# Last expert step's weights in two halves, last loads in order of use, one product moved behind another

## The edit

In the last expert step the gate/up weights come in eight loads in place of four: first chunks 0 to 3 of the inner dimension of all four matrices, then chunks 4 to 7; TensorE waits for the first halves before chunk 0 and for the second ones before chunk 4. The final stage's loads are put into another order, with semaphores to match: of the residual only tiles 0 and 1 are loaded before the wait for the scatters, the rest stands between the loads of `y_pairs`. In the middle phase the second half of the last gate block (n = 3) is multiplied after head 7's state product in place of after head 6's.

```diff
-                    if 1 <= hh < 7:
-                        n, hf = (hh + 1) // 2, (hh + 1) % 2
+                    if 1 <= hh < 6 or hh == 7:
+                        n, hf = (3, 1) if hh == 7 else ((hh + 1) // 2, (hh + 1) % 2)
...
         def gate_up(s):
-            pe.wait_ge(m.gu_loaded[s % GU_BUFS], 64 * (s // GU_BUFS + 1))
+            pe.wait_ge(*((m.gu_first_half, 64) if s == LAST else (m.gu_loaded[s % GU_BUFS], 64 * (s // GU_BUFS + 1))))
             pe.wait_ge(xev, s + 1)
             if s >= 2:
                 pe.wait_ge(acd, s - 1)
             for c in range(KC):
+                if s == LAST and c == KC // 2:
+                    pe.wait_ge(m.gu_loaded[s % GU_BUFS], 64 * (s // GU_BUFS + 1))
...
 def load_gate_up(sp, m, ins, s, experts):
 
+    if s == LAST:
+        for h in range(2):
+            cs = slice(KC // 2 * h, KC // 2 * (h + 1))
+            for u, e in enumerate(experts):
+                for k, name in enumerate(("w_e_gate", "w_e_up")):
+                    w = ins[name][0].rearrange("g e (p c) f -> (g e) p c f", p=128)
+                    sp.dma_start(m.gu[s % GU_BUFS][:, u, k, cs], w[e][:, cs]).then_inc(m.gu_loaded[s % GU_BUFS] if h else m.gu_first_half, 16)
+        return
...
     def sync(sp):
-        for t in range(NT):
-            sp.dma_start(x2[0:ROWS[t], t, :], m.x2_dram[tile_cols(t), :]).then_inc(x2ld, 16)
-        sp.dma_start(gp[:, :], m.mod_dram[0, 5 * D:].partition_broadcast(128)).then_inc(g2ld, 16)
+        sp.dma_start(gp[:, :], m.mod_dram[0, 5 * D:].partition_broadcast(128)).then_inc(gpld, 16)
+        for t in range(EARLY):
+            load_x(t, x2ld)
         for b in range(NB):
             sp.dma_start(gn[NS * b:NS * b + NS], m.mod_dram[1 + b, 5 * D:].partition_broadcast(NS)).then_inc(g2ld, 16)
+        sp.wait_ge(m.all_scattered, 1)
+        for t in range(3):
+            load_y(t)
+        load_x(2, x2late[2 - EARLY])
         sp.dma_start(fn[:, :], ins["final_norm"].partition_broadcast(128)).then_inc(g2ld, 16)
-        sp.wait_ge(m.all_scattered, 1)
-        for t in range(NT):
-            r = ROWS[t]
-            sp.dma_start(y[t][0:r], m.y_dram[256 * t:256 * t + 2 * r, :].rearrange("(p k) d -> p k d", k=2)).then_inc(yl[t], 16)
+        load_y(3)
+        load_x(3, x2late[3 - EARLY])
+        load_y(4)
+        load_x(4, x2late[4 - EARLY])
```

More of the change, by code:

```diff
@@ L2681, in final_programs @@
     ss, rs = m.fin_ss, sb("fin_rs", [128, NT])
-    g2ld, x2ld = sem("g2_loaded"), sem("x2_reloaded")
+    gpld, g2ld, x2ld, x2late = sem("g2_prompt_loaded"), sem("g2_loaded"), sem("x2_reloaded"), [sem(f"x2_reloaded{t}") for t in range(EARLY, NT)]
     yl = [sem(f"y_loaded{t}") for t in range(NT)]
@@ L2691, in sync, with load_x, load_y @@
     def sync(sp):
-        for t in range(NT):
-            sp.dma_start(x2[0:ROWS[t], t, :], m.x2_dram[tile_cols(t), :]).then_inc(x2ld, 16)
-        sp.dma_start(gp[:, :], m.mod_dram[0, 5 * D:].partition_broadcast(128)).then_inc(g2ld, 16)
+        def load_x(t, to):
+            sp.dma_start(x2[0:ROWS[t], t, :], m.x2_dram[tile_cols(t), :]).then_inc(to, 16)
+        def load_y(t):
+            r = ROWS[t]
+            sp.dma_start(y[t][0:r], m.y_dram[256 * t:256 * t + 2 * r, :].rearrange("(p k) d -> p k d", k=2)).then_inc(yl[t], 16)
+        sp.dma_start(gp[:, :], m.mod_dram[0, 5 * D:].partition_broadcast(128)).then_inc(gpld, 16)
+        for t in range(EARLY):
+            load_x(t, x2ld)
         for b in range(NB):
             sp.dma_start(gn[NS * b:NS * b + NS], m.mod_dram[1 + b, 5 * D:].partition_broadcast(NS)).then_inc(g2ld, 16)
+        sp.wait_ge(m.all_scattered, 1)
+        for t in range(3):
+            load_y(t)
+        load_x(2, x2late[2 - EARLY])
         sp.dma_start(fn[:, :], ins["final_norm"].partition_broadcast(128)).then_inc(g2ld, 16)
-        sp.wait_ge(m.all_scattered, 1)
-        for t in range(NT):
-            r = ROWS[t]
-            sp.dma_start(y[t][0:r], m.y_dram[256 * t:256 * t + 2 * r, :].rearrange("(p k) d -> p k d", k=2)).then_inc(yl[t], 16)
+        load_y(3)
+        load_x(3, x2late[3 - EARLY])
+        load_y(4)
+        load_x(4, x2late[4 - EARLY])
         for t in range(NT):
@@ L2758, in vector @@
         last.then_inc(dg, 1)
-        dve.wait_ge(g2ld, 16 * (NB + 2))
-        dve.wait_ge(x2ld, 16 * NT)
+        dve.wait_ge(gpld, 16)
+        dve.wait_ge(x2ld, 16 * EARLY)
         def finish(t):
+            dve.wait_ge(g2ld, 16 * (NB + 1))
             dve.wait_ge(fr, 2 * t + 2)
@@ L2786, in vector @@
             else:
+                dve.wait_ge(x2late[t - EARLY], 16)
                 dve.wait_ge(ysum, t + 1)
@@ L2869, in program @@
             m.gu_loaded = [kept(f"gu_loaded{i}") for i in range(GU_BUFS)]
+            m.gu_first_half = kept("gu_first_half")
             m.wd_loaded = [kept(f"wd_loaded{i}") for i in range(WD_BUFS)]
```

## What the kernel has to compute

```python
m = jax.nn.sigmoid(ga) * (a_out @ w_pa) + jax.nn.sigmoid(gb) * (b_out @ w_pb)   # ga is h @ w_in[:, 6160:7184]
...
S = S * jnp.exp(g_last)[..., None, None] + jnp.einsum('bhck,bhcv->bhkv', k_i * ..., v_new)   # state update
...
for gi in range(N_GROUPS):
    a = jnp.einsum('btd,edf->btef', h, w_e_gate[gi])
    u = jnp.einsum('btd,edf->btef', h, w_e_up[gi])
    act = jax.nn.silu(a) * u * combine[..., gi, :, None]
    out = out + jnp.einsum('btef,efd->btd', act, w_e_down[gi])
...
x = x + g2 * hier_moe(...)
y = rmsnorm(x, final_norm)
```

## Where the time went without the edit

| | before |
|---|---|
| time, median of 3 (lowest to highest) | 1196.32 us (1195.31 to 1197.29) |
| profiled execution: own time | 1194.61 us |
| profiled execution: span | 1192.8 us |
| TensorE busy | 1071.5 us (90%) |
| VectorE busy | 560.3 us (47%) |
| ScalarE busy | 249.6 us (21%) |
| DMA traffic | 226.33 MB, mean 190 GB/s |
| expert gate/up products (L2473), busy | 130.1 us |
| of which idle before them, waiting for gate/up weights | 21.3 us |

### Its profile

One profiled execution on the slowest core, in us unless ns is written; L12 is line 12 of the kernel. 1 busy time (PEld: TensorE's weight loads), 2 busy tenths in 40 slices (PEclk: granted clock), 3 DMA queues, 4 the chain that ended last, 5 costly groups with the idle time before them and its releaser, 6 DMA issues. The chain is left out here.

```text
span 1192.8 us, 14860 instructions
## 1 busy us (share of the span) xinstructions
PE 1071.5 (90%) x5798; PEld 704.7 (59%) x5798; DVE 560.3 (47%) x1105; ACT 249.6 (21%) x671; POOL 153.2 (13%) x299
## 2 busy tenths in 40 slices
PE   4699998999999999999989999999945998978776
PEld 2254777777777887889667777754423333322222
DVE  2222737567888494476655555353365111110127
ACT  2100010467632122464110010101110110100012
POOL 2000500111414000023010000100011211111101
PEclk9899999999999999899989999999967999998898
DMA  9967743142424444124362423359276999999984
GB/s 363 287 226 194 221 76 74 25 126 73 74 62 71 106 71 80 37 73 129 120 238 71 75 90 118 88 158 318 95 254 225 415 421 415 419 419 419 420 301 145
DMA packets 93089, 226.33 MB, mean 190 GB/s; under 512 B 21278, under 2 KB 39951, under 8 KB 78782
## 3 DMA queue, kind: packets, MB, share of 16 engines
q1 hardware_dynamic: 83270, 202.70, 52.0%
q10 hardware_dynamic: 4624, 12.75, 3.1%
q0 software_dynamic: 5120, 9.88, 2.4%
HBM read 210.60 MB, written 23.08 MB: 196 GB/s over the span
## 5 line engine op out<-in xcount | busy, mean ns | idle before, releaser
L2473 PE MATMUL ps<-w_gate_up,xT 128*64 128x512 f32 x528 | 130.1, 632 | 21.3 <-DMA w_gate_up<-w_e_up 21.3
L2473 PEld LDWEIGHTS ps<-w_gate_up,xT 128*64 128x64 f32 x528 | 40.6, 145 | 108.1 <-issue 78.8
L2635 DVE TENSOR_TENSOR act<-silu_gate,ps 128x256 f32<-128x256 f32 x17 | 7.2, 421 | 200.5 <-ACT silu_gate L2430 200.5
L659 PE MATMUL ps<-hT,w_ring 128*128 128x288 f32 x384 | 96.6, 412 | 3.6 <-PEq L106 3.6
L659 PEld LDWEIGHTS ps<-hT,w_ring 128*128 128x128 f32 x384 | 73.3, 193 | 23.6 <-issue 3.9
L2490 PE MATMUL ps<-w_down,actT 128*64 128x512 f32 x264 | 62.1, 599 | 8.8 <-DVE actT L2639 8.8
L1308 PE MATMUL ps<-hT,w_ring 128*128 128x288 f32 x264 | 67.8, 407 | 0.0
L1593 DVE SCALAR_TENSOR_TENSOR conv_y<-z_staged,convT,conv_y 128x600 f32<-128x600 f32 x72 | 59.7, 842 | 8.4 <-ACT conv_y L1047 6.6
L422 PE MATMUL ps<-w_ring,hT 128*128 128x512 f32 x128 | 57.6, 610 | 6.1 <-DMA w_ring<-w_in 6.1
L1308 PEld LDWEIGHTS ps<-hT,w_ring 128*128 128x128 f32 x264 | 49.4, 190 | 13.1 <-issue 0.5
L422 PEld LDWEIGHTS ps<-w_ring,hT 128*128 128x128 f32 x128 | 24.7, 196 | 36.4 <-issue 30.1
(11 more groups left out here) (538 smaller groups left out, 1980.2 us busy)
## 6 DMA issues: line engine op xcount, KB each, us to landing
w_ring<-w_in SPq DMA_DIRECT2D x16, 2048.0 KB, 13.9
w_gate_up<-w_e_gate SPq DMA_DIRECT2D x32, 1024.0 KB
w_gate_up<-w_e_up SPq DMA_DIRECT2D x32, 1024.0 KB
w_down<-w_e_down SPq DMA_DIRECT2D x32, 1024.0 KB, 25.7
w_ada_slots<-w_ada SPq DMA_DIRECT2D x10, 2048.0 KB, 9.1
w_ring<-w_ada SPq DMA_DIRECT2D x2, 2048.0 KB, 12.1
w_ring<-w_pa SPq DMA_DIRECT2D x2, 2048.0 KB, 7.8
w_ring<-w_pb SPq DMA_DIRECT2D x2, 2048.0 KB, 8.1
```

Of the source, the lines that this page charges most:

```text
L659: last = nc.tensor.matmul(psum[:, bank + hf, 0:HALF], w[:, c, 128 * q:128 * q + 128], x[:, c, HALF * hf:HALF * hf + HALF], start=c == 0, s ...
L2473: last = te.matmul(psum[side(u), s % 2, :], xT[:, s % 2, c, side(u)], gu[s % GU_BUFS][:, u, :, c, :], start=c == 0, stop=c == KC - 1)
```

## A guess before measuring

The prediction took the last VectorE update, the last expert step's weight wait and the scattered rows as bounds; 1.4 + 0.9 = 2.3 us, with some tenths 2.5 us, gave 1193.8 us, range 1191.8 to 1195.9 us.

## On the chip

Run time stayed within half a per cent, down by 0.39%.

The kernel with the change takes 1192.24 us (median of 10 runs, 1189.40 to 1194.86); the kernel before takes 1196.49 us in the runs of the same comparison (median of 10, 1195.31 to 1199.36). The ratio is 0.9961, with a 95% interval of 0.9948 to 0.9973: faster by 0.39%, between 3.2 and 6.2 us.

The account below looks back on a forecast made before the run.

Parts of the forecast that it names:

- its largest term: End of the middle phase: exchanging head 7's state product with the gate half ends the phase 1.4 us sooner.
- some tenths: End of the middle phase: perhaps some tenths of a us more where the last state's store closed the phase.
- That all behind it keeps the gain: Behind the middle phase: all that follows waits for work ahead of it, so the 1.4 us should reach the end.
- The last expert step: Last gate/up products: halved weight loads remove TensorE's idle time of 1.29 us, a gain of 1.25 us.
- What the end keeps of it: Kernel end: of the 1.25 us, about 0.3 us or all is kept, by the scatter's landing; counted as 0.9 us.
- feared the scattered rows: Kernel end: first product on scattered rows waits 0.24 us for its DMA; an unchanged scatter landing keeps only about 0.3 us.
- The loads put between the scattered rows: Final stage: the loads put between come ahead of their use and cost nothing.
- the feared way to a slower kernel: Final stage: third and fourth tile delayed 2.4 us, middle phase's gain lost, about 1197.5 us; slower by over 0.2%: chance 0.05.

## Looking back

### Why the prediction held, and which of its terms were off

The kernel took 1192.24 us against 1196.49 us, a ratio of 0.9961 (0.9948 to 0.9973). The prediction was a gain of 2.5 us, to 1193.8 us, with a range of 1191.8 to 1195.9 us: the direction held, and the time lies in the range, but 1.6 us below the forecast, since its largest term was too small. The main cause is the end of the middle phase. There the update of the last head's state on VectorE and its store closed the phase, and the state product that they wait for stood behind a 4.15 us gate product of TensorE that had no need to come first. With the two products exchanged, the time from the state product of the head before the last to the first product of the next phase fell from 10.96 us to 8.69 us, both in the whole change and in a kernel that had this part alone. That kernel ran at 0.9970 of the time of before (0.9955 to 0.9986), about 3.6 us faster; the other two parts together, without it, gave 0.9981 (0.9965 to 0.9998). These two intervals overlap, and it is the traces that give the middle phase the larger share (2.8 us against 0.6 to 1.0 us).

Point by point:

- **The middle phase was put at 1.4 us and gave 2.8 us.** The direction and the mechanism were right, the size was not. The prediction took the engine that ends last as what opens the barrier, and so held the copy behind the moved product (it ends at 597.25 us) against VectorE's end of before (597.50 us, on a timeline in which head 6's product starts at 589.03 us; after, at 590.45 us). In the traces the next phase's first work begins 2.05 us behind the end of the store's issue before (597.90 to 599.95 us) and 2.07 us behind it after (597.03 to 599.10 us), but only 1.85 us behind the copy: the last update with its store closed the phase in both, and not the copy. A kernel that left the gate product out, so that the copy was done 6 us before VectorE, had 8.67 us all the same. That makes 2.27 us. Whether the barrier waits for the store's issue or for VectorE's update just ahead of it no run parts: it opens 2.45 to 2.47 us behind the end of that update too. The prediction had named "some tenths" for the case that the store closed the phase.
- **A term was missing there.** TensorE's wait at the barrier fell from 4.69 us to 2.63 us in the traces, since the moved product keeps it at work, and the first 16 products of the next phase took 5.65 us in place of 6.20 us. All five traces with the product in its old place have 6.20 to 6.48 us, the two with it moved 5.65 us and 5.52 us. The granted clock of the first 5 us was 0.54 before, 0.66 after and 0.68 with this part alone, against 1.00 in the 5 us that follow; 0.50 is the lower of its two levels, 1.2 GHz, and 1.00 is 2.4 GHz. The Trainium skill's page "TensorE: Matmul & The Clock Gate" (Part 1: The HAM clock gate) says that the clock has just these two rates and goes by how busy the array has lately been, and these rows agree. The length of the wait alone doesn't order the kernels, though: with the product left out TensorE waited 6.69 us, and the 16 products took 5.92 us, with the clock at 0.60 in the first 5 us. So the shorter products come with the moved product in both traces that have it, but what sets the clock there stays open.
- **That all behind it keeps the gain held.** From the next phase's first product to the down products of step 15 before took 540.10 us and after 539.45 us, so the gain reached the experts whole, with the 0.55 us on top and 0.1 us more.
- **The last expert step was put at 1.25 us and gave 1.5 us.** The last gate/up products now start 3.48 us behind the down products of the step before, in place of 4.95 us, with no wait for weights between. The prediction had read this rightly off the 1.29 us of idle time. The Trainium skill's page "Perfetto Trace Analysis" (DMA Optimizations) says that splitting DMAs into smaller chunks may allow some of them to start sooner, and that the whole may end sooner where the DMA engines are generally idle. Here they were not idle (busy 0.99 of their time in the 30 us before the last products of the kernel before); the products started sooner because they need only half of the weights to begin, by 1.5 us and not by a half of their 7.09 us, as TensorE was busy until then.
- **What the end keeps of it was put at 0.9 us and was 0.62 us, for another reason.** The prediction feared the scattered rows, and read 0.24 us in front of the first product on them as a wait. That was no such wait, as the same 0.24 us stands there after, with no DMA behind it: before, the rows came just in time, and they became a wait once the last step's result came 1.5 us sooner. The new order of loads removed TensorE's wait for them wholly: the last scatter landed after 4.71 us in place of 8.50 us, and in the kernel with the new order alone after 3.36 us, while with the halves alone it still took 8.75 us and 8.18 us, and TensorE waited 3.80 us and 3.21 us for the rows in its two traces, so that none of the gain reached the end. Neither of the two parts alone shortened the time from step 15 to the last store (48.14 us before): the new order had 48.09 us, the halves 48.19 us and, in their other trace, 50.65 us. Together they cut it to 47.13 us, and to 47.52 us in the whole change. This stretch can be 2.5 us longer in one trace than in another of the same kernel, so the size of this gain rests on these two traces being below all six others, which begin at 48.02 us. What took the rest is the product that spreads the last step's rows: it began 1.81 us behind its operand in place of 1.32 us, and its 8 products took 5.37 us in place of 5.08 us, as TensorE's granted clock was 0.68 in place of 0.72. In the two traces of the halves alone the same products came after a shorter pause of TensorE (2.56 and 3.24 us; 3.75 us before, 4.23 us in the whole change) and took 3.67 us at a clock of 1.00; there the wait for the rows used that up.
- **The loads put between the scattered rows cost nothing**, as was said: no product of the tiles waited for a DMA after. So the feared way to a slower kernel, a wait for the third and fourth tile, did not come.

The marks add up to 2.27 + 0.55 + 0.62 = 3.4 us; the whole stretch from the state product of the head before the last to the last store's issue is 3.54 us shorter (599.20 us before, 595.66 us after). In the kernel with the middle phase's part alone it is 595.51 us, so single traces don't show what the end adds to it. The timed gain is 3.2 to 6.2 us by its interval and 4.25 us by the medians; the interval (from 3.2 us) holds the sum at its lower end, and whether the rest is chance of the runs or a gain that one trace doesn't show stays open. Three other timed ratios agree poorly with their traces: the gate product left out (0.9993, where its trace has the shorter phase but 2.45 us more at the end), the halves and order together (0.9981, where the trace has 1.0 us), and the halves alone (0.9980, with an interval of 0.9964 to 0.9995, where the trace shows no gain; run again, 0.9991 with an interval that takes in 1). Why the spreading product starts 0.8 to 2.3 us late in all but one of the eight traces, when nothing in them holds it, was not tried. The Trainium skill's page "Runtime: NRT & Kernel Launch" (Instruction fetch mechanics) says that a taken branch to instructions that aren't at hand makes an engine wait for their fetch; a branch stands right ahead of that product, but no run here shows that this is the cause.

### What to carry to other kernels

At the end of a phase that a barrier closes, follow each engine's last work back and put the product that feeds the longest chain first; work that only needs to be done some time in the phase goes behind it, where it also keeps TensorE from standing idle into the next phase. Splitting the last weight load pays only the idle time that stands before the product, and only if the next condition moves too: here the halves and the order of the loads each gave nothing in the trace alone and 0.6 to 1.0 us together. A gain of a few tenths of a per cent is read better between marks inside a trace than from whole executions, whose single times lie 4 to 10 us apart; but take a second trace, as one stretch here came out 2.5 us longer in one of two runs of the same kernel.

### What the runs showed of the hardware

- A scatter of 128 rows lands much sooner when few loads stand beside it: 4.71 us, 4.80 us and 3.36 us after its issue with the reordered loads, against 7.58 us to 8.75 us in the five traces with the old order. While it was under way, the DMA engines were busy 0.33 of their time in the whole change; before, 0.81 in the first 3.2 us and 0.45 in the rest.
- What 8 products of the same size cost depended on the clock that TensorE was granted behind a pause: behind 3.80 us of waiting for rows they took 6.26 us at 0.59, behind 3.21 us in another run of the same kernel 3.70 us at 1.00. The 8 products that spread the last step's rows took 3.67 us at 1.00 behind 2.56 us without work, 5.08 us at 0.72 behind 3.75 us, 5.37 us at 0.68 behind 4.23 us and 6.15 us at 0.59 behind 4.77 us.
- The idle time alone doesn't tell the clock: at the start of the phase behind the barrier 6.69 us of it was followed by a granted clock of 0.60, 4.69 us by 0.54 and only 2.63 us by 0.66, where 3.24 us at the kernel's end was followed by 1.00.
